# Last prompt tile and sample merged as one unit of 192 moving tokens, and the order of the query lane changed at its tile boundaries

## Chip, cores and metric

The kernel runs on one core of one Trainium2 chip. The metric is the device time of one execution in microseconds; the time of a kernel is the median of its timed runs. The profile comes from one more execution, recorded by the hardware profiler.

## What is computed

One layer of a streaming encoder for a prompt of 1024 tokens and a sample of 64, with shared float32 weights and D = 1024. Three branches (forgetting attention "fox", a convolution module, attention into a memory) each give 512 features a token. The part that matters here is what follows them:

```python
gates = sigmoid((rmsnorm(x) @ w_in)[..., OFF_G:].reshape(N, T, 3, 1024))
o_conv = silu(layernorm(y)) @ w_conv_o            # y: depthwise convolution
merged = gates[:, :, 0] * (fox @ w_fox_o) + gates[:, :, 1] * o_conv + gates[:, :, 2] * (mem @ w_mem_o)
x = x + merged @ w_out
x = x + peer(rmsnorm(x))

def peer(h):      # 8 heads, 2 x 128 keys a head, 16384 experts
    q = (h @ w_q).reshape(B, 8, 2, 128)
    s1, s2 = q[:, :, 0] . keys1, q[:, :, 1] . keys2
    # 16 best sums of a head choose 16 experts: rows u[idx] and v[idx]
    return sum(softmax(top) * gelu(h . u[idx]) * v[idx])
```

## The kernel before

Tokens are worked on in nine tiles: eight of 128 prompt tokens and the sample's 64. The program is written by hand for each engine, in its order; semaphores join the engines. Tile 0 of the prompt goes ahead of the others: its experts' rows are gathered (POOL issues the gathers) and summed (DVE) while the other eight tiles are still being merged. Two functions are touched.

**`opening`** (L1722) does the gated merge of the other eight tiles. Its work is 24 units: three branches in the order memory, convolution, fox (`PAIRS`), and in each the tiles 1 to 8; tile 8 is the sample, with 64 rows. A unit has two halves of 512 columns. For each half PE makes the gate logits (`unit_logits` L2047: eight products over k, with the tile's tokens of `x_T` as the stationary side and 512 weight columns moving, L2058) and the branch's product (`unit_product` L2061: four such products, L2072). Each float32 product runs as two instructions. ACT makes the sigmoid (`unit_gates` L2191), DVE multiplies and adds what the earlier branches gave (`gated_unit` L2442), and SP stores the half in the DRAM tensor `m`, the sample's last half twice, as rows 64 to 127 repeat rows 0 to 63. Around them:
- SP's queue loads x of unit u + 2 when the logits of unit u are done (`load_xT` L1834; two buffers, even and odd units), the convolution rows, and what is to be added (`load_before` L1846).
- The weight columns of a branch are two chunks (halves). ACT's queue asks for those of the next branch at the end of one, each when the last logits that read the old chunk are done (`next_columns` L2270, issue L2275; `BRANCH_ENDS`, units 7 and 15). To that end the first logits of units 7 and 15 are made one unit ahead.
- In the convolution branch a tile is turned to rows one unit ahead (`turn_conv` L2076), gets its statistics and norm on DVE and its root on ACT, is turned back (`turn_normed` L2089) and goes through the silu on ACT into one of four buffers.
- DVE's own stream at this time is tile 0's row sums, one step a gathered row (a dot product with a u row, a weighted sum of a v row). Where the units' pieces stand in the orders of DVE and ACT is planned: `UNIT_US`, `STEP_US` and `CHAIN_US` estimate when a unit ends, and `unit_step(u)` turns that into a step (`units_of`, ACT L2255, DVE L2495).
- In units 17 to 22 PE, ACT and DVE also prepare the lane's first tile (`ahead`): its merged rows are turned, projected, get residual and norm, and its first four queries are made.

**`experts`** (L2550) takes the tiles in the order `prompt_tile`, with the sample at position SHORT = 3 and the last prompt tile at position NE = 7. The lane (`front`, PE L2915, ACT L3139, DVE L3495) is a loop over the tiles' heads. For each head R: PE makes the query (`query` L2882, 16 instructions of 256 columns at L2896), ACT copies it (`keep_query` L3094), PE turns it (`turn_query`) and ACT copies that (`keep_turned`), PE makes the scores (`score`, L2912), ACT copies them out (`keep_scores` L3106) into a held buffer or into one of two staging buffers that are stored to DRAM (`store_side` L3120). Within the eight heads of a tile stands the preparation of the next tile t + 1:
- SP loads its merged rows (`load_merged` L2693); PE turns them (`turn_merged` L2855, at L2865) and ACT copies them into `mT` (`keep_merged` L3073); PE makes the out-projection (`project_out` L2868).
- DVE adds the residual (L3410); ACT makes square and root at the seventh head (`square` L3077, root L3083); DVE makes the scale (L3415) and the normed rows `h2` (L3419).
- PE turns these (`turn_h2` L2876, at L2879) and ACT copies them (`keep_h2` L3085, at L3092); the first query of tile t + 1 waits for that.

The order on PE at a tile's last head is query(R), score(R-1), turn_query(R), turn_h2(t+1); on ACT at the seventh head keep_query, store_side, keep_scores, square, keep_turned, and at the eighth keep_query, store_side, keep_scores, keep_turned, keep_h2:

```python
                    turn_query(R)
                    if t < NE and R == NH * (t + 1) - 1:
                        turn_h2(t + 1)
```

Behind the lane comes the table: PE turns blocks of 128 u rows and multiplies them with all tokens of some tiles (`turn_block` L2936, with a negative identity in a product at L2947 that takes the upper half off). ACT makes that negative identity at the head of its `table` (L3200), after the last scores are copied (`upper_h` at R == HEADS - 3 makes the first halves of the tokens). After the table come gathered rows of the last tiles to the end. All through lane, table and tail DVE works on gathered rows (dots L3445, sums L3481), which POOL's gathers bring in a few buffers in turn.

## Time and profile before

| | |
|---|---|
| three timed runs, median (lowest to highest) | 3507.59 us (3506.28 to 3515.86) |
| profiled execution, its own time | 3508.75 us |
| its span in the trace | 3506.9 us |
| granted TensorE clock, mean over the span | 0.977 |
| PE, weight loads of PE (PEld) busy | 3239.3 us (92%), 2078.5 us (59%) |
| DVE, ACT, POOL busy | 2894.3 us (83%), 1658.8 us (47%), 2079.1 us (59%) |
| HBM traffic over the span | 340 GB/s |

PE is TensorE's matmuls, PEld its weight loads (they may run beside PE), DVE is VectorE, ACT ScalarE, POOL GpSimd, SP SyncE; a q behind the name is the engine's sequencer. Idle time of an engine that does not set the pace costs nothing, and a busy share is a mean over stages with different limits: opening's units (716 to 1267 us), lane (to 1670), table (to 2600) and the rest. A released-by in the trace names the event that came last before an instruction ran. "issue" is time for which the profile shows no wait.

### The profile page before, as it was taken

What the parts mean: (1) busy time and instruction counts of PE and PEld (TensorE: products, weight loads), DVE (VectorE), ACT (ScalarE), POOL (GpSimd) and SP (SyncE); (2) the same over time, 40 slices, a digit from 0 to 9 for tenths busy, and PEclk for the clock granted to TensorE, in tenths of its full rate; (3) what the DMA queues carried; (4) which work ended last, traced back from release to release, by engine and by line L of the source; (5) the groups of instructions that cost most, each with busy time, mean ns of one, the idle gap of its engine ahead of it and who ended that gap; (6) DMA issues with size and microseconds to landing.
All of it is one profiled execution on the core that took longest, in us unless ns stands there. A gap on an engine that the chain in (4) does not pass through costs nothing.

```text
span 3506.9 us, 46288 instructions
## 1 busy us (share of the span) xinstructions
PE 3239.3 (92%) x13367; PEld 2078.5 (59%) x13367; DVE 2894.3 (83%) x6811; ACT 1658.8 (47%) x3853; POOL 2079.1 (59%) x1825
## 2 busy tenths in 40 slices
PE   9999899999999989999899999999957788889987
...
GB/s 224 134 60 141 134 188 159 251 371 316 377 347 377 353 339 392 362 380 365 393 410 410 403 402 398 406 404 400 404 381 386 398 410 410 410 393 409 409 409 325
DMA packets 426506, 1195.90 MB, mean 341 GB/s; under 512 B 64674, under 2 KB 138870, under 8 KB 425487
## 3 DMA queue, kind: packets, MB, share of 16 engines
...
q8 instruction: 110, 1.80, 0.2%
...
HBM read 1113.44 MB, written 79.34 MB: 340 GB/s over the span
## 4 chain that ended last, share of the span: by engine, by line
PE 29%; DMA 22%; DVE 19%; issue 8%; POOL 5%; ACT 1%; ACTq 0%; DVEq 0%; SPq 0%; POOLq 0%
PE open_sums_ps L2058 8%; DMA late_v_rows<-in_peer_v,late_kept_idx 8%; DMA late_spare_rows<-in_peer_v,late_kept_idx 6%; DVE late_x L3481 6%; PE open_h_T_ps L2072 4%; DVE late_u_rows L3445 3%; PE open_h_T_ps L2872 3%; PE open_q_and_scores_ps L2896 3%; DMA late_u_rows<-in_peer_v,late_kept_idx 2%; PE open_sums_ps L2896 2%; POOL late_u_rows L2802 2%; PE open_rows_ps L3043 2%; DMA table_sample_rows<-in_peer_v,table_twin_idx 2%; POOL late_v_rows L2823 1%; PE open_sums_ps L1979 1%
## 5 line engine op out<-in xcount | busy, mean ns | idle before, releaser
L2802 POOL DMA_INDIRECT late_u_rows<-in_peer_u,late_kept_idx x320 | 481.9, 1506 | 211.4 <-DVE late_dots L3445 175.6
L3445 DVE CUSTOM_DVE_ANT_0 late_u_rows<-late_u_rows,open_rows_ps 128x1024 f32<-128x1024 f32 x432 | 522.3, 1209 | 30.1 <-DMA late_u_rows<-in_peer_u,table_twin_idx 15.5
L2823 POOL DMA_INDIRECT late_v_rows<-in_peer_v,late_kept_idx x448 | 429.5, 959 | 176.5 <-issue 125.3
L3481 DVE SCALAR_TENSOR_TENSOR late_x<-late_v_rows,late_weights,late_x 128x1024 f32<-128x1024 f32 x368 | 471.8, 1282 | 24.3 <-DMA late_v_rows<-in_peer_v,late_kept_idx 16.9
L2965 PE MATMUL open_q_and_scores_ps<-table_h_T_upper,table_u_T_upper 128*128 128x512 f32 x1024 | 424.8, 415 | 0.0
L2965 PE MATMUL open_q_and_scores_ps<-table_h_T_lower,table_u_T_upper 128*128 128x512 f32 x1024 | 402.6, 393 | 0.0
L2965 PE MATMUL open_q_and_scores_ps<-table_h_T_upper,table_u_T_lower 128*128 128x512 f32 x1024 | 402.2, 393 | 0.0
L1952 POOL DMA_INDIRECT open_u_rows<-in_peer_u,late_expert_idx x144 | 201.3, 1398 | 255.5 <-DVE late_dots L2404 141.1
L2823 POOL DMA_INDIRECT late_spare_rows<-in_peer_v,late_kept_idx x256 | 240.4, 939 | 122.7 <-issue 50.7
L3180 ACT ACTIVATE table_u_T_lower<-open_h_T_ps 128x512 fp32r<-128x512 f32 x256 | 152.5, 596 | 201.6 <-PE open_h_T_ps L2949 200.5
L3176 ACT ACTIVATE table_u_T_upper<-open_h_T_ps 128x512 fp32r<-128x512 f32 x256 | 152.4, 595 | 196.7 <-PE open_h_T_ps L2943 195.1
L3254 ACT ACTIVATE table_diag<-identity,table_weights 128x128 f32<-128x128 f32 x512 | 176.1, 393 | 131.3 <-PE open_sums_ps L3043 112.6
L2965 PEld LDWEIGHTS open_q_and_scores_ps<-table_h_T_upper,table_u_T_lower 128*128 128x128 f32 x1024 | 193.1, 189 | 43.9
L2965 PEld LDWEIGHTS open_q_and_scores_ps<-table_h_T_lower,table_u_T_upper 128*128 128x128 f32 x1024 | 194.5, 190 | 32.1
L2965 PEld LDWEIGHTS open_q_and_scores_ps<-table_h_T_upper,table_u_T_upper 128*128 128x128 f32 x1024 | 194.6, 190 | 30.5
L2424 DVE SCALAR_TENSOR_TENSOR late_x<-open_v_rows,late_weights,late_x 128x1024 f32<-128x1024 f32 x144 | 184.7, 1282 | 32.5 <-issue 27.3
L1214 POOL TENSOR_SCALAR attn_probs<-attn_probs,attn_row_scale 128x256 f32<-128x256 f32 (+2 forms) x68 | 95.9, 1416 | 169.7 <-DVE attn_row_scale L1333 169.6
L499 POOL TENSOR_TENSOR front_w_lower<-front_w_raw,front_w_upper 128x512 fp32r<-128x512 f32 x59 | 88.8, 1523 | 175.9 <-ACT front_w_upper L738 175.1
L2404 DVE CUSTOM_DVE_ANT_0 open_u_rows<-open_u_rows,open_rows_ps 128x1024 f32<-128x1024 f32 x144 | 174.4, 1211 | 20.6 <-DMA open_u_rows<-in_peer_u,late_expert_idx 20.3
L3232 ACT ACTIVATE table_apart<-open_h_T_ps,table_less_lane 128x512 bf16<-128x512 f32 x128 | 87.9, 687 | 207.1 <-PE open_h_T_ps L3006 206.2
L1938 POOL DMA_INDIRECT open_v_rows<-in_peer_v,late_expert_idx x144 | 139.7, 970 | 71.3 <-DVE late_x L2424 35.6
L914 DVE SCALAR_TENSOR_TENSOR front_x_and_conv_y<-front_conv_input_T,front_conv_taps,front_x_and_conv_y 128x1118 f32<-128x1118 f32 x114 | 168.8, 1481 | 1.8
...
## 6 DMA issues: line engine op xcount, KB each, us to landing
table_u_block<-in_peer_u SPq DMA_DIRECT2D x128, 512.0 KB, 7.7
...
```

The source lines that it names most:

```text
L914: ins = dve.scalar_tensor_tensor(yj, a[:, k:k + CONV_OUT], taps[:, j, k:k + 1], yj, ALU.mult, ALU.add)
L1952: pool.indirect_dma_start(O.u[b][:], None, io["peer_u"][0], bass.IndirectOffsetOnAxis(ap=rows_of(n), axis=0)).then_inc(s_u[b], 16)
L2058: ins = pe.matmul(pSums[0:rows, h, :], x_T(u)[:, k, 0:rows], columns(j, k), start=(k == 0), stop=(k == KC - 1))
L2404: dve.tensor_tensor_reduce(row[:], row[:], h2_rows, 1.0, 0.0, ALU.mult, ALU.add, dots[:, n % COLS:n % COLS + 1]).then_inc(s_dot, 1)
L2424: dve.scalar_tensor_tensor(rows_summed(m)[:], O.v[b][:], wt[:, m % COLS:m % COLS + 1], rows_summed(m)[:], ALU.mult, ALU.add).then_inc(s_vs ...
L2802: pool.indirect_dma_start(u[k % U_RING][:], None, io["peer_u"][0], bass.IndirectOffsetOnAxis(ap=rows_of(n), axis=0)).then_inc(s_u[k % U_RI ...
L2823: pool.indirect_dma_start(slot[:], None, io["peer_v"][0], bass.IndirectOffsetOnAxis(ap=rows_of(m), axis=0)).then_inc(arrived, 16)
L2896: ins = pe.matmul(query_bank(R)[:, 0:2 * NK], rows_T[:, k, :], columns[:, k, :], start=(k == 0), stop=(k == KC - 1))
L2965: ins = pe.matmul(pQS[:, b % 2, 0:TABLE_COLS], us[b % 2][:, k, :], hs[:, k, :], start=(k == 0 and i == 0), stop=(k == KC - 1 and i == 2))
L3254: act.activation(diag[k % DIAGS][:, 0:rows], twins[:] if rows == SAM else c.ident[:], ACT.Copy, scale=weight_of(m)).then_inc(s_diag, 1)
L3445: dve.tensor_tensor_reduce(u[k % U_RING][:], u[k % U_RING][:], h2_rows, 1.0, 0.0, ALU.mult, ALU.add, dots[:, n % COLS:n % COLS + 1]).then_ ...
L3481: dve.scalar_tensor_tensor(rows[:], slot[:], weight_of(m), rows[:], ALU.mult, ALU.add).then_inc(s_vsum, 1)
```

## The change

**Units.** In each branch the last two units (tile 7 of 128 tokens and the sample of 64) are made together as four quarters of 256 columns. The weights are now the stationary side (128 x 128) and the 192 tokens of both tiles move; a quarter is two blocks of 128 columns, each with eight products for the logits and four for the branch's product. The results are therefore by feature (128 features x 192 tokens) and go to a new DRAM tensor `m_wide`. The quarters keep the numbers (u, h) of the two units they stand for. x of both tiles is loaded by halves of k into the two buffers: unit 7's buffer k 0 to 3, unit 8's k 4 to 7. Behind the first branch's pair, x of both next units is loaded after the pair's last logits; behind the second one, unit 16's x is still asked for at unit 14, into another place. In the convolution branch both tiles must be through the silu before the first wide product, into columns of `memT`; the second one is turned, normed and turned back one unit earlier than it was. The planner's constants are set anew.

**Lane.** The tiles at positions SHORT and NE are loaded by feature from `m_wide` straight into `mT`, without turn_merged and keep_merged. On PE turn_h2 moves ahead of the previous score and of turn_query; on ACT the square of the next tile moves ahead of the query copy of the same head, and keep_h2 ahead of the score copy. The negative identity is made in the lane, at R == HEADS - 3, no longer at the table's head.

The diff, cut to its core:

```diff
@@ -1683,8 +1683,11 @@
-UNIT_US, STEP_US, UNIT_AT, PROJECT_US = 20.7, 3.95, 9.0, 14.5
-CHAIN_US = {**{u: 0.8 for u in range(NT - 1, 2 * NT - 1)}, 17: 1.3, 18: PROJECT_US + 7.5, 19: 4.7, 20: 5.4, 21: 5.4, 22: 0.7}
+WIDE = P + SAM
+QUARTER, WIDE_KS = 2 * WIDE, 4
+UNIT_US, STEP_US, UNIT_AT, PROJECT_US = 20.7, 3.75, 9.0, 14.5
+CHAIN_US = {**{u: 0.8 for u in range(NT - 1, 2 * NT - 1)}, 6: -2.0, 7: -7.2, 14: -1.2, 15: -7.2,
+            17: 1.3, 18: PROJECT_US + 7.5, 19: 4.7, 20: 5.4, 21: 5.4, 22: -4.3, 23: -5.0}
@@ -1716,6 +1719,37 @@
 UNIT_OF = {unit_step(u): u for u in range(UNITS_OPEN)}
+def wide(u):
+    return u % NT >= NT - 2
+def gates_step(u, h):
+    if h == 0:
+        return unit_step(u) - (4 if u in BRANCH_ENDS else 3)
+    return unit_step(u) - (1 if wide(u) and u + 1 not in BRANCH_ENDS else 2)
+CONV_UNITS = range(NT, 2 * NT)
+GATES_OF = {}
+for u_ in range(UNITS_OPEN):
+    for h_ in range(2):
+        GATES_OF.setdefault(gates_step(u_, h_), []).append((u_, h_))
+def conv_step(v, back):
+    return unit_step(v - 1) - back - (v == CONV_UNITS[-1])
+def silu_step(v):
+    return unit_step(v - 1) + (-2 if v == CONV_UNITS[-1] else 1)
@@ -1788,6 +1822,27 @@
+    def quarter(u, h):
+        return 2 * (u % NT - (NT - 2)) + h
+    def wide_x(u, k):
+        first = u - u % NT + NT - 2
+        flat = x_T(first + k // WIDE_KS).rearrange("p k t -> p (k t)")
+        return flat[:, k % WIDE_KS * WIDE:(k % WIDE_KS + 1) * WIDE]
+    def x_loads(u):
+        return 16 * sum(2 if wide(v) else 1 for v in range(u % 2, u + 1, 2))
+    def gated_shape(u):
+        return (P, QUARTER) if wide(u) else (unit(u)[2], BANK)
@@ -1833,7 +1888,13 @@
         def load_xT(u):
             t, rows = unit(u)[1:]
-            sp.dma_start(x_T(u)[:, :, 0:rows], scr["xT"][t, :, :, 0:rows]).then_inc(s_xT[u % 2], 16)
+            if not wide(u):
+                sp.dma_start(x_T(u)[:, :, 0:rows], scr["xT"][t, :, :, 0:rows]).then_inc(s_xT[u % 2], 16)
+                return
+            ks = slice(u % 2 * WIDE_KS, (u % 2 + 1) * WIDE_KS)
+            both = x_T(u).rearrange("p k t -> p (k t)")[:, 0:WIDE_KS * WIDE].rearrange("p (k t) -> p k t", k=WIDE_KS)
+            for t, at, n in ((NT - 1, 0, P), (NT, P, SAM)):
+                sp.dma_start(both[:, :, at:at + n], scr["xT"][t, :, ks, 0:n]).then_inc(s_xT[u % 2], 16)
@@ -1889,7 +1953,9 @@
             sp.wait_ge(s_ulog, 2 * u + 2)
-            if u + 2 < UNITS_OPEN:
+            if u % NT == NT - 1 and u + 1 < UNITS_OPEN and u + 1 != (len(PAIRS) - 1) * NT:
+                load_xT(u + 1)
+            if u + 2 < UNITS_OPEN and (u % NT != NT - 2 or u + 2 == (len(PAIRS) - 1) * NT):
                 load_xT(u + 2)
@@ -1916,12 +1982,13 @@
-                sp.dma_start(scr["m"][t - 1, 0:rows, cols], O.gated[ring][0:rows, :]).then_inc(s_mst[ring], 16)
-                if u + 1 == UNITS_OPEN:
-                    sp.dma_start(scr["m"][t - 1, rows:P, cols], O.gated[ring][0:rows, :]).then_inc(s_mst[ring], 16)
+                if wide(u):
+                    q = quarter(u, h)
+                    sp.dma_start(wide_rows[:, 2 * q:2 * q + 2, :].rearrange("p n t -> p (n t)"), O.gated[ring][:, 0:QUARTER]).then_inc(s_mst[ring], 16)
...
+                    sp.dma_start(scr["m"][t - 1, 0:rows, cols], O.gated[ring][0:rows, :]).then_inc(s_mst[ring], 16)
@@ -2047,11 +2114,23 @@
         def unit_logits(u, h):
...
             if h == 0:
-                pe.wait_ge(s_xT[u % 2], 16 * (u // 2 + 1))
+                pe.wait_ge(s_xT[u % 2], x_loads(u))
...
                 pe.wait_ge(s_sck, KEPT[6])
+            if wide(u):
+                q = quarter(u, h)
+                j = chunk_of(u, q // 2)
+                for i in range(2):
+                    at = q % 2 * 2 * P + i * P
+                    for k in range(KC):
+                        if q == i == 0 and k == WIDE_KS:
+                            pe.wait_ge(s_xT[1], x_loads(u + 1))
+                        ins = pe.matmul(pSums[:, h, i * WIDE:(i + 1) * WIDE], columns(j, k)[:, at:at + P], wide_x(u, k),
+                                        start=(k == 0), stop=(k == KC - 1), skip_group_check=True)
+                ins.then_inc(s_ulog, 1)
+                return
@@ -2063,11 +2142,20 @@
             if br == 2:
-                pe.wait_ge(s_silu, u - NT + 2)
+                pe.wait_ge(s_silu, NT + 1 if wide(u) else u - NT + 2)
...
                 pe.wait_ge(s_sck, KEPT[3 if h else 7])
+            if wide(u):
+                tokens = wide_conv if br == 2 else (L.memT if br else L.foxT)[:, :, (NT - 1) * P:(NT - 1) * P + WIDE]
+                for i in range(2):
+                    at = (2 * quarter(u, h) + i) * P
+                    for k in range(BK):
+                        ins = pe.matmul(pH[:, h, i * WIDE:(i + 1) * WIDE], L.w_branch[name].buf[:, k, at:at + P], tokens[:, k, :],
+                                        start=(k == 0), stop=(k == BK - 1), skip_group_check=True)
+                ins.then_inc(s_uprod, 1)
+                return
@@ -2131,13 +2219,15 @@
                 unit_logits(u, 0)
-            if follows:
+            if follows and u + 1 != CONV_UNITS[-1]:
...
             unit_logits(u, 1)
+            if u + 1 == CONV_UNITS[-1]:
+                turn_normed(u + 1)
@@ -2152,8 +2242,10 @@
             unit_product(u, 1)
-            if follows:
+            if follows and u + 1 != CONV_UNITS[-1]:
                 turn_normed(u + 1)
+            if u + 2 == CONV_UNITS[-1]:
+                turn_conv(u + 2)
@@ -2206,8 +2298,11 @@
         def silu_conv(u):
...
             act.wait_ge(s_ynT, u - NT + 2)
+            dst = conv_rows[u % CONV_RING][:, :, 0:rows]
+            if wide(u):
+                dst = wide_conv[:, :, P:WIDE] if u == CONV_UNITS[-1] else wide_conv[:, :, 0:P]
             for k in range(BK):
-                ins = act.activation(conv_rows[u % CONV_RING][:, k, 0:rows], pS[:, 0, k * P:k * P + rows], ACT.Silu,
+                ins = act.activation(dst[:, k, :], pS[:, 0, k * P:k * P + rows], ACT.Silu,
@@ -2253,19 +2348,16 @@
         def units_of(n):
-            if n + 2 in UNIT_OF and NT <= UNIT_OF[n + 2] + 1 < 2 * NT:
-                root_conv(UNIT_OF[n + 2] + 1)
-            if UNIT_OF.get(n + 5) in BRANCH_ENDS:
-                unit_gates(UNIT_OF[n + 5], 0)
-                next_columns(UNIT_OF[n + 5], 0)
...
-            if n - 1 in UNIT_OF and NT <= UNIT_OF[n - 1] + 1 < 2 * NT:
-                silu_conv(UNIT_OF[n - 1] + 1)
+            for v in CONV_UNITS:
+                if n == conv_step(v, 2):
+                    root_conv(v)
+            for u, h in GATES_OF.get(n, ()):
+                unit_gates(u, h)
+                if u in BRANCH_ENDS:
+                    next_columns(u, h)
+            for v in CONV_UNITS:
+                if n == silu_step(v):
+                    silu_conv(v)
@@ -2689,10 +2783,28 @@
     def units_at(units, steps, n):
...
+    def by_features(t):
+        return t in (SHORT, NE)
+    def merged_loads(t):
+        return 16 * (t + (t >= SHORT))
+    def turned_until(t):
+        return sum(not by_features(o) for o in range(t + 1))
     def sync(sp):
         def load_merged(t):
             sp.wait_ge(s_hturn, t)
-            sp.dma_start(h2[:], scr["m"][NE if t == SHORT else prompt_tile(t)]).then_inc(s_m, 16)
+            if t == SHORT:
+                for k in range(2):
+                    sp.dma_start(mT[:, :, k * SAM:(k + 1) * SAM], scr["m_wide"][:, :, P:WIDE]).then_inc(s_m, 16)
+            elif t == NE:
+                sp.dma_start(mT[:], scr["m_wide"][:, :, 0:P]).then_inc(s_m, 16)
+            else:
+                sp.dma_start(h2[:], scr["m"][prompt_tile(t)]).then_inc(s_m, 16)
@@ -2866,8 +2978,11 @@
         def project_out(t, i):
-            if i == 0:
-                pe.wait_ge(s_mT, t + 1)
+            if i == 0 and by_features(t):
+                pe.wait_ge(s_m, merged_loads(t))
+                pe.wait_ge(s_hT, t)
+            elif i == 0:
+                pe.wait_ge(s_mT, turned_until(t))
@@ -2919,16 +3034,16 @@
                     query(R)
+                    if t < NE and R == NH * (t + 1) - 1:
+                        turn_h2(t + 1)
...
                     if t < NE:
-                        if h == merged_at:
+                        if h == merged_at and not by_features(t + 1):
...
                     turn_query(R)
-                    if t < NE and R == NH * (t + 1) - 1:
-                        turn_h2(t + 1)
@@ -3141,20 +3256,21 @@
                     R = NH * t + h + (FIRST_KEPT if t == 0 else 0)
+                    if t < NE and h == (3 if t == 0 else 6):
+                        square(t + 1)
...
                         store_side(R - 2)
+                    if t < NE and R == NH * (t + 1) - 1:
+                        keep_h2(t + 1)
...
                         keep_scores(R - 1)
-                    if t < NE and h == (0 if t == 0 else 1):
+                    if t < NE and h == (0 if t == 0 else 1) and not by_features(t + 1):
                         keep_merged(t + 1)
-                    if t < NE and h == (3 if t == 0 else 6):
-                        square(t + 1)
                     keep_turned(R)
-                    if t < NE and R == NH * (t + 1) - 1:
-                        keep_h2(t + 1)
...
                         upper_h()
+                        act.activation(B.minus[:], c.ident[:], ACT.Copy, scale=-1.0).then_inc(s_const.sem, 1)
@@ -3197,7 +3313,6 @@
             act.wait_ge(s_outp, NE + 1)
-            act.activation(B.minus[:], c.ident[:], ACT.Copy, scale=-1.0).then_inc(s_const.sem, 1)
```

Not shown: sigmoid, multiply and add, and the load of what is to be added, take the shapes of `gated_shape` where they took (rows, 512); DVE's `units_of` puts statistics and norm at `conv_step(v, 3)` and `conv_step(v, 2)`; `turn_merged` and `keep_merged` count their loads and copies by `merged_loads` and `turned_until`.

## Rows read from the trace of the kernel before

**Rows 1.** Windows, all engines: busy us (instructions), granted clock, DMA share, GB/s
```profile
716.00:1267.00 551.00, 540.79 (x1354) 240.63 (x1353) 460.56 (x869) 184.07 (x253) 328.59 (x275) 0.99 0.96 355
1267.00:1670.00 403.00, 374.53 (x1656) 282.97 (x1656) 345.41 (x653) 133.84 (x286) 267.50 (x241) 0.97 0.97 371
1670.00:2600.00 930.00, 891.58 (x4353) 727.62 (x4354) 899.56 (x2166) 507.57 (x1374) 662.76 (x524) 0.98 1.02 400
2600.00:3507.00 907.00, 755.66 (x2700) 334.61 (x2699) 718.46 (x2255) 478.68 (x983) 596.42 (x621) 0.96 1.00 397
```

**Rows 2.** Timeline of PE, end of the table: start, us, what, [idle before <- releaser]
```profile
2599.80 3.65 PE L3043 MATMUL open_sums_ps<-late_v_rows,table_diag 128*64 128x512 f32 x4 [18.70 <-DMA late_v_rows<-in_peer_v,table_twin_idx]
```

**Rows 3.** Waits, 716 to 1277 us: us in total, times, longest
```profile
DVE open_gated L2447 <- PE open_h_T_ps L2072: 33.8, 9, 12.7
```

**Rows 4.** Waits, 1277 to 1640 us
```profile
DVE late_x_scale L3415 <- ACT late_x_root L3083: 20.2, 4, 5.8
...
DVE late_x_scale_kept L3415 <- ACT late_x_root L3083: 12.7, 3, 5.3
```

**Rows 5.** Chain of waits, end of branch one: start, us, what
```profile
839.80 20.74 PE open_sums_ps L2058 x48
```

**Rows 6.** Chain of waits, one tile of the lane
```profile
1429.45 0.44 PE open_q_and_scores_ps L2912 x4
1429.89 0.87 PE open_h_T_ps L2865 x8
...
1430.98 3.46 PE open_q_and_scores_ps L2896 x16
```

**Rows 7.** Groups by line and form, PE's weight loads: busy us, mean ns
```profile
L2058 PEld LDWEIGHTS open_sums_ps<-open_weight_columns,open_x_T 128*128 128x128 f32 x288 | 54.2, 191 | 64.0 <-issue 64.0
```

**Rows 8.** Timeline of ACT, end of branch one, its DMA issues
```profile
875.10 1.34 ACTq L2275 DMA_DIRECT2D open_weight_columns<-in_w_in  x3
```

**Rows 9.** Timeline of PE, last pieces of the next branches' second chunks
```profile
898.89 1.13 PE L2058 MATMUL open_sums_ps<-open_weight_columns,late_h 128*128 128x512 f32 x2 [1.06 <-DMA open_weight_columns<-in_w_in]
...
1074.50 1.70 PE L2058 MATMUL open_sums_ps<-open_weight_columns,w_mem_o 128*128 128x512 f32 x2 [0.82 <-DMA open_weight_columns<-in_w_in]
```

**Rows 10.** Tile open_x_T: its loads
```profile
DMA to landing us min/median/max: 4.4/7.2/10.5
```

**Rows 11.** Timeline, end of branch three
```profile
1252.69 8.62 SPq L1544 DMA_DIRECT2D late_w_q_high<-in_peer_w_q  x8
...
1259.36 7.03 PE L2072 MATMUL open_h_T_ps<-w_fox_o,fox_T 128*64 128x512 f32 x16
...
1269.60 5.31 PE L2896 MATMUL open_q_and_scores_ps<-late_w_q_high,late_h_T 128*128 128x256 f32 x16 [3.21 <-issue]
...
1276.93 1.06 PE L2865 MATMUL open_h_T_ps<-identity,late_first_merged 128*128 128x128 f32 x8 [2.02 <-DVE open_gated L2447]
```

**Rows 12.** Timeline and chain, first and last boundary of the lane
```profile
1300.28 3.62 PE L2896 MATMUL open_sums_ps<-late_w_q_high,late_h_T 128*128 128x256 f32 x16
...
1309.11 1.97 PE L2879 MATMUL open_h_T_ps<-identity,late_h 128*128 128x128 f32 x8 [4.30 <-DVE late_h L3419]
...
1312.19 6.21 PE open_q_and_scores_ps L2896 x16
...
1614.49 1.22 DVE L3410 TENSOR_TENSOR late_tile_sum<-open_h_T_ps,late_tile_sum 128x1024 f32<-128x1024 f32 x1
...
1618.24 0.20 ACT L3259 ACTIVATE late_gelu<-late_dots 128x4 f32<-128x4 f32 x1
...
1622.13 3.62 PE L2896 MATMUL open_sums_ps<-late_w_q_high,late_table_h_T 128*128 128x256 f32 x16
...
1630.59 3.72 PE L2896 MATMUL open_q_and_scores_ps<-late_w_q_low,late_table_h_T 128*128 128x256 f32 x16 [1.11 <-ACT late_table_h_T L3092]
```

**Rows 13.** Timeline, start of the table
```profile
1673.48 0.38 ACT L3118 ACTIVATE late_side_stage<-open_q_and_scores_ps 128x256 f32<-128x256 f32 x1 [3.72 <-DMA scr_side<-late_side_stage]
...
1674.69 1.11 PE L2943 MATMUL open_h_T_ps<-identity,table_u_block 128*128 128x128 f32 x4 [5.00 <-ACT table_minus_identity L3200]
```

45 lines of the change are left out of this document (23 added, 22 removed).

## The prediction

> **What bounds the kernel now.** I read the stretches first [rows 1]. The columns to see are the busy times of PE and DVE and the moved GB/s. From 716 to 1267 us (the opening's 24 units) PE is busy 541 of 551 us while DVE has 90 us free: PE sets the pace. From 1267 to 1670 (the lane) PE has 28 us free and DVE 58: a chain that runs PE, ACT, DVE in turn sets it. From 1670 to 2600 (the table) DVE is busy 900 of 930 and PE 892, so both are near their end; from 2600 on neither is, and 397 GB/s of gathered rows are. The end of the table settles which of the two is late there: PE's first sum over gathered rows waits 18.7 us for its row [rows 2]. So the row stream (POOL, DMA, DVE) is the later one at 2600, and a saving on PE before 1670 is worth at the end only what it lets DVE start earlier. DVE can be let go earlier: in the opening it waits for a unit's product, 33.8 us in nine times [rows 3], and in the lane for the root of the squares, 32.9 us in seven times [rows 4].
>
> **The wide units.** A narrow unit is 24 float32 products of 512 columns, two instructions each. The chain of waits shows 48 of them in 20.74 us, 429 ns each [rows 5]: 20.6 us a unit, and as much for the sample's unit, whose 64 tokens are the stationary side. Two units are 41.2 us. The changed pair has four quarters of 16 x 2 logits and 8 x 2 product instructions, 192 columns each. The trace has no such shape; its neighbours are 256 columns at 216 ns and 128 columns at 110 ns [rows 6], both 0.84 to 0.86 ns a column, both with fresh weights for each instruction. 192 columns are 161 ns by that (ends: 161, and 191, the duration of one weight load [rows 7]; I take 161, since in the 128-column row loads follow each other at 110 ns). A quarter is 32 x 0.161 = 5.15 us of logits and 2.58 us of product, four are 30.9 us: **10.3 us less for each of three branches**.
>
> Not all of it arrives. At the ends of branches one and two the second column chunk of the next branch is asked for when the pair's last logits are done, at 875.10 [rows 8]; its last piece starts PE's last pair of products at 898.89 [rows 9], 24 us later; at the second end 1074.50 is the like. In between PE had two products of a unit, two turns of 0.44 and two stretches of logits, 3 x 6.87 + 0.88 = 21.5 us; now the products take 5.15 and the sum is 19.8. The stall takes the difference: 1.7 us are lost each time, 8.6 remain (10.3 if the pieces come earlier by as much). At the first end, x of the next unit is now loaded only after those same logits, 5.6 us before its use; such a load lands in 4.4 to 10.5 us, median 7.2 [rows 10], and it and its successor travel beside the chunk. Price 0 to 5 us; I take 3, as 1 MB more at the rows' 355 GB/s is 2.9 us. The second end has that x early, but its two convolution tiles must be ready before the first wide product: turn, statistics, norm and turn back get two quarters, 10.3 us, for two of DVE's steps of 4 us. Price 0 to 3, taken 1. At the third end PE waits for the 4 MB of high query weights, asked for from 1252.69 on, in use at 1269.60, 3.2 us after the last product [rows 11]; if their 16.9 us run from the third quarter of logits, 6.9 of 10.3 remain, if they run from the fourth, 8.6; I take 7.7. The last gated half was behind the 16th row's dot, and PE waited 2.0 us for it at 1276.93 [rows 11]; the new step puts it ahead of that dot: 2.0 won. The first chunk has 16.3 instead of 21.5 us until its use, by the same counting; price 0 to 2, taken 0.
> Opening: 5.6 + 7.6 + 7.7 + 2.0 = **22.9 us**. Sigmoids, multiplies and stores of 384 columns for 512 hide beside PE; the sample's store in two copies goes.
>
> **The lane.** A tile boundary runs from the end of the eighth query to the next tile's first. The first is 1303.74 to 1312.19, with PE 4.3 us waiting for normed rows; the last 1625.59 to 1630.59 [rows 12]; the seven sum to 36.2 us. In each ACT comes to the square behind a query copy and a score copy, the latter waiting for a side store to leave its buffer, and DVE stands up to 5.8 us for the root [rows 4]. With the square first, it needs only the residual: at the last boundary DVE's residual ended at 1615.7 and ACT was free at 1618.4 [rows 12]; square, table load and root are 1.05 + 1.28 + 0.29 = 2.6 us, so the root is there at 1621.1, about when DVE comes for it (5.8 before it got it), and before the query to be copied ends. Then PE turns the normed rows straight after the query, 0.87 us; score and turned query (0.66) run under ACT's copy of 1.03; the next query starts 2.05 us after the last. Six boundaries at 2.05 and the first, whose tile has only four heads, at 3.45: 15.8, **saved 20.5**. After the first and longest gap the next query took 6.21 us instead of 3.46 [rows 6, 12], the granted clock being lower after the idle (the lane's mean is 0.97 [rows 1]); a shorter gap gives back 0 to 2.75, I take 2. Tiles three and seven skip eight transposes, 0.87 us each [rows 6]: 1.7; ACT's copies of them were hidden. Their loads in 256-byte and 512-byte pieces have some 12 us until the projection: nothing, at most 2 if they land late. Lane: **24.2 us**.
>
> **The table's start.** PE waits 5.0 us for the negative identity, which sits behind a score copy that waits 3.7 us [rows 13]. It moves into the lane, but the first upper copy stays behind the same score copy, and PE needs that next: 1 us won, bounds 0 and 5. Table and tail keep their work and bytes; they only start earlier.
>
> **Does DVE follow?** It must lose 22.9 of 90 idle us in the opening and about 25 of 58 in the lane; left are 12% and 9% idle, where the table shows 3%. So yes, though with little to spare. Sum: 22.9 + 24.2 + 1 = 48 us. The profiled execution took 3508.75 us (span 3506.9), 1.2 above the median; 3508.75 - 48 = **3461 us**.
>
> **Rivals.**
> *The row stream doesn't follow.* For: table and tail are DVE's and the DMA's, the lane's rows move at 371 GB/s beside 400 later, and each ring holds three or four rows. Against: in the opening POOL waits on DVE, not DVE on rows. Then the opening gives only DVE's longest wait, 12.7 us [rows 3], and the lane half of 24: 3508.75 - 25 = 3484 us.
> *The edits don't bind.* Roots come earlier, but the residual's place in DVE's order becomes the wait, and the wide pairs' time goes into chunks and x at both ends. The worst prices above leave 1.6 + 3.6 + 6.9 = 12.1 of the opening; if the lane gives nothing either, and these 12 only lengthen the 18.7 us that PE is early by at the table's end [rows 2], 3508 us.
> *Slower: normed rows late.* Turn-back now stands ahead of the previous score on PE, and its copy ahead of the score copy on ACT. If DVE's norm ends late, score, query turn and side store queue behind it. Each us of lateness counts seven times. With the opening won, a boundary must grow from its mean 5.2 to over 10 us, norms ending some 8 us after the eighth query (the first tile's ended 5 after); at 10.5 us it is 3508.75 - 22.9 + 37 = 3523 us. Against: the root's wait goes, and DVE arrives before it in all seven.
> *Slower: weight loads show.* If a 191 ns load stood bare ahead of every instruction, a 192-column one would cost 352 ns, a pair 67.6 us for 41.2, and three branches 79 more: 3508.75 + 79 - 24 = 3564 us. The 128-column rows at 110 ns [rows 6] leave it little. The Trainium skill, "TensorE: Matmul & The Clock Gate", Part 3, The mechanism, says just this: a weight load overlaps a running product only when their row groups differ, and here all use the full array. By that rule the sum would be 3564; the trace does not agree, as its loads of 191 ns vanish behind pitches of 110 and 216.
>
> **How the numbers follow.** Forecast 0.62. Row stream 0.21, edits without effect 0.07, norms late 0.07, bare loads 0.03. About 0.3% (10.5 us) is what a measurement of this kernel tells from no change. Faster by more: 0.62 + 0.21 = 0.83; within: 0.07; slower: 0.10. Range: down by the bounds not taken, 3 (x) + 1 (convolution) + 0.9 (query weights) + 3.4 (both stalls) + 1.4 (first boundary) + 0.75 (clock) + 4 (identity), and 3 by which DVE's last norm gains more than PE's boundary (5.8 against 3), 17 in all, to 3443; up through the row stream's 3484 to 3495, where the 191 ns end (4 x 48 x 0.03 x 3 = 17) adds to part of that loss. The forecast's own range is 3445 to 3478.
>
> **What would show it.** Right: 192-column instructions at 161 ns; four quarters in 31 us; a stall at both chunk ends 1 to 3 us longer; boundaries near 2 us; no wait of DVE for the root; the table starting some 47 us earlier and ending as much earlier. Wrong: a pitch near 191 or above; PE waiting for x, for the second convolution tile, or for normed rows; or a table that starts 47 us earlier and ends only 25 earlier, with DVE waiting on rows.

## The result, and the profile after

The changed kernel takes 3487.43 us (median of six runs), the kernel before 3510.35 us in the same comparison: ratio 0.994 (95% interval 0.9929 to 0.995), and 0.9931 (0.9917 to 0.9944) in a second comparison. Faster by 23 us, where 48 were forecast. The profiled execution took 3482.99 us, the lowest of its six; by the two profiles' spans (3506.9 and 3481.1) the difference is 25.8 us. The page of the changed kernel, span and busy times:

```profile
span 3481.1 us, 46835 instructions
...
PE 3211.1 (92%) x13639; PEld 2122.7 (61%) x13639; DVE 2895.3 (83%) x6811; ACT 1654.2 (48%) x3850; POOL 2080.8 (60%) x1825
```

The same stretches as [rows 1], with the same columns:

```profile
716.00:1267.00 551.00, 524.81 (x1683) 297.30 (x1682) 468.82 (x893) 182.76 (x254) 338.55 (x286) 0.97 0.98 365
1267.00:1670.00 403.00, 377.46 (x1672) 285.13 (x1671) 362.97 (x667) 140.28 (x305) 280.41 (x246) 0.97 1.00 381
1670.00:2600.00 930.00, 884.29 (x4310) 716.02 (x4308) 883.49 (x2154) 502.34 (x1362) 653.09 (x520) 0.98 1.02 401
2600.00:3507.00 907.00, 747.28 (x2672) 331.85 (x2671) 707.10 (x2231) 473.08 (x973) 584.80 (x609) 0.96 0.97 385
```

The column that I had read past is the last but one. The DMA share was 0.96 and 0.97 in opening and lane before, is 0.98 and 1.00 now, and 1.02 in the table in both kernels (the share counts the time of packets, and comes out a little above 1 at its highest). DVE had room in opening and lane, and the change makes room on PE; the DMA engines had some five per cent.

Points of the timeline of the kernel before: the first product of branch two; ACT's first request for the columns of branch three, that branch's first logits, a late piece of its columns and its first product; the lane's last query and the table's first product of tokens.

```profile
899.86 7.03 PE L2072 MATMUL open_h_T_ps<-w_conv_o,mem_T 128*128 128x512 f32 x16
...
1035.94 3.78 ACTq L2275 DMA_DIRECT2D open_weight_columns<-in_w_in  x8
...
1057.16 10.57 PE L2058 MATMUL open_sums_ps<-open_weight_columns,w_mem_o 128*128 128x512 f32 x24
...
1072.55 1.13 PE L2058 MATMUL open_sums_ps<-open_weight_columns,w_mem_o 128*128 128x512 f32 x2 [0.79 <-DMA open_weight_columns<-in_w_in]
...
1075.99 8.20 PE L2072 MATMUL open_h_T_ps<-w_fox_o,fox_T 128*128 128x512 f32 x16
...
1663.97 3.62 PE L2896 MATMUL open_sums_ps<-late_w_q_high,late_table_h_T 128*128 128x256 f32 x16
...
1679.41 0.63 PE L2965 MATMUL open_q_and_scores_ps<-table_h_T_upper,table_u_T_upper 128*128 128x512 f32 x1
```

The same engine of the changed kernel at the three branch ends:

```profile
841.84 1.57 PE L2130 MATMUL open_sums_ps<-open_x_T,open_weight_columns 128*128 128x192 f32 x8 [1.44 <-DMA open_x_T<-scr_xT]
...
877.73 9.21 PE L2137 MATMUL open_sums_ps<-open_weight_columns,late_h 128*128 128x512 f32 x16 [4.84 <-DMA late_h<-scr_xT]
...
894.07 7.03 PE L2160 MATMUL open_h_T_ps<-w_conv_o,mem_T 128*128 128x512 f32 x16
...
1035.79 5.36 PE L2155 MATMUL open_h_T_ps<-mem_T,w_conv_o 128*128 128x192 f32 x32
...
1040.99 5.31 PE L2137 MATMUL open_sums_ps<-open_weight_columns,w_mem_o 128*128 128x512 f32 x12
...
1063.81 1.13 PE L2137 MATMUL open_sums_ps<-open_weight_columns,w_mem_o 128*128 128x512 f32 x2 [0.82 <-DMA open_weight_columns<-in_w_in]
1065.77 1.64 PE L2137 MATMUL open_sums_ps<-open_weight_columns,w_mem_o 128*128 128x512 f32 x2 [0.84 <-DMA open_weight_columns<-in_w_in]
...
1067.20 8.26 PE L2160 MATMUL open_h_T_ps<-w_fox_o,fox_T 128*128 128x512 f32 x16
...
1256.77 5.69 PE L3011 MATMUL open_q_and_scores_ps<-late_w_q_high,late_h_T 128*128 128x256 f32 x16 [8.95 <-issue]
...
1262.29 1.04 PE L2977 MATMUL open_h_T_ps<-identity,late_first_merged 128*128 128x128 f32 x8
```

The three ends, in order. First: two waits for x (1.44 at 841.84, 4.84 at 877.73) and a slow stretch of logits behind the second; the first product of branch two comes 5.8 us earlier (forecast 5.6). Second: the pair ends 16.2 us earlier (1040.99 for 1057.16, the next logits' start), but the next branch's columns let its first product start only 8.8 us earlier, so 3.0 more (forecast 7.6): from the next branch's first logits to its first product 26.2 us pass, before 18.8. The last pieces of the columns (256 KB each) come 1.95 us apart in both kernels (1063.81 and 1065.77; 1072.55 and 1074.50 [rows 9]). Third: the last product ends at 1247.8 and PE waits 8.95 us for the high query weights, where before it waited 3.21 [rows 11]: 12.8 earlier in all, 4.0 more (forecast 7.7). The gated half no longer stops the first turn, 1.8 more. The 32 instructions of 192 columns at 1035.79 take 5.20 us until the next ones start, 162 ns each.

When the two halves of columns (ACT's queue) and the query weights (SP's) were asked for:

```profile
1025.60 4.01 ACTq L2367 DMA_DIRECT2D open_weight_columns<-in_w_in  x8
...
1036.21 1.79 ACTq L2367 DMA_DIRECT2D open_weight_columns<-in_w_in  x2
...
1237.45 7.08 SPq L1544 DMA_DIRECT2D late_w_q_high<-in_peer_w_q  x8
```

The lane and the table's start, on PE:

```profile
1290.54 1.09 PE L2994 MATMUL open_h_T_ps<-identity,late_h 128*128 128x128 f32 x8 [1.31 <-DVE late_h L3534]
...
1292.75 3.72 PE L3011 MATMUL open_q_and_scores_ps<-late_w_q_high,late_h_T 128*128 128x256 f32 x16 [0.45 <-ACT late_h_T L3207]
...
1322.47 5.28 PE L3011 MATMUL open_q_and_scores_ps<-late_w_q_low,late_h_T 128*128 128x256 f32 x16 [2.42 <-DMA late_w_q_low<-in_peer_w_q]
...
1344.74 1.04 PE L2994 MATMUL open_h_T_ps<-identity,late_h 128*128 128x128 f32 x8
...
1346.89 3.72 PE L3011 MATMUL open_q_and_scores_ps<-late_w_q_low,late_h_T 128*128 128x256 f32 x16 [0.45 <-ACT late_h_T L3207]
...
1367.02 6.90 PE L2987 MATMUL open_h_T_ps<-late_w_out,late_merged_T 128*128 128x512 f32 x12 [7.23 <-DMA late_merged_T<-scr_m_wide]
...
1639.38 5.31 PE L3011 MATMUL open_sums_ps<-late_w_q_high,late_table_h_T 128*128 128x256 f32 x16
...
1652.31 0.80 PE L3064 MATMUL open_h_T_ps<-table_u_T_upper,table_minus_identity 128*128 128x512 f32 x1 [5.09 <-ACT table_u_T_upper L3292]
...
1655.23 0.63 PE L3080 MATMUL open_q_and_scores_ps<-table_h_T_upper,table_u_T_upper 128*128 128x512 f32 x1
```

and what DVE waited for the root (waits from 1277 to 1640 us; [rows 4] had 32.9 us):

```profile
DVE late_x_scale L3530 <- ACT late_x_root L3198: 3.0, 3, 1.3
...
DVE late_x_scale_kept L3530 <- ACT late_x_root L3198: 2.7, 2, 1.7
```

All boundaries but the first are 2.15 us from query to query, as at 1346.89; the first is 3.68, as forecast 3.45. DVE's wait for the root is 5.7 us. But PE waits 2.42 us for low query weights, and 7.23 us for the sample's merged columns. The last query is 24.6 us earlier than before, the first table product 24.2, the end 25.8. These sizes are of one profile of each kernel; those of the second profile of the changed kernel (after_again, below) differ by several us at single waits.

### The profile page after: what moved, and what is told of

Read it like the earlier page. It is cut to its first block, busy times and chain, and to the rows that moved or that the text cites. A ratio compares the mean times of both kernels' runs of the same rounds, so it can differ in the third digit from the quotient of the medians.

```text
span 3481.1 us, 46835 instructions
## 1 busy us (share of the span) xinstructions
PE 3211.1 (92%) x13639; PEld 2122.7 (61%) x13639; DVE 2895.3 (83%) x6811; ACT 1654.2 (48%) x3850; POOL 2080.8 (60%) x1825
## 4 chain that ended last, share of the span: by engine, by line
PE 27%; DMA 24%; DVE 18%; issue 8%; POOL 5%; ACT 1%; SPq 0%; ACTq 0%; DVEq 0%; POOLq 0%
DMA late_v_rows<-in_peer_v,late_kept_idx 9%; PE open_sums_ps L2137 6%; DMA late_spare_rows<-in_peer_v,late_kept_idx 6%; DVE late_x L3596 5%; DVE late_u_rows L3560 3%; PE open_h_T_ps L2160 3%; DMA late_u_rows<-in_peer_v,late_kept_idx 3%; PE open_h_T_ps L2987 3%; PE open_q_and_scores_ps L3011 2%; POOL late_u_rows L2914 2%; PE open_rows_ps L3158 2%; PE open_sums_ps L3011 2%; PE open_sums_ps L2130 1%; DMA table_sample_rows<-in_peer_v,table_twin_idx 1%; PE open_sums_ps L2046 1%
## 5 line engine op out<-in xcount | busy, mean ns | idle before, releaser
L3560 DVE CUSTOM_DVE_ANT_0 late_u_rows<-late_u_rows,open_rows_ps 128x1024 f32<-128x1024 f32 x432 | 522.3, 1209 | 22.2 <-DMA late_u_rows<-in_peer_u,table_twin_idx 10.7
L2496 DVE CUSTOM_DVE_ANT_0 open_u_rows<-open_u_rows,open_rows_ps 128x1024 f32<-128x1024 f32 x144 | 174.4, 1211 | 19.4 <-DMA open_u_rows<-in_peer_u,late_expert_idx 19.3
```

Of the source, the lines that this page charges most:

```text
L2496: dve.tensor_tensor_reduce(row[:], row[:], h2_rows, 1.0, 0.0, ALU.mult, ALU.add, dots[:, n % COLS:n % COLS + 1]).then_inc(s_dot, 1)
L3560: dve.tensor_tensor_reduce(u[k % U_RING][:], u[k % U_RING][:], h2_rows, 1.0, 0.0, ALU.mult, ALU.add, dots[:, n % COLS:n % COLS + 1]).then_ ...
```

## The experiments

All ratios are against the kernel before. "Table" is the start of the table's first product in that run's profile, "rest" the time from there to the end of its span.

| run | ratio, 95% interval | table | rest |
|---|---|---|---|
| before | | 1679.4 | 1827.5 |
| changed | 0.994 (0.9929 to 0.995) | 1655.2 | 1825.9 |
| after_again | 0.9931 (0.9917 to 0.9944) | 1655.6 | 1826.4 |
| lane_only | 0.9935 (0.9923 to 0.9948) | 1663.3 | 1823.8 |
| units_only | 0.9958 (0.9945 to 0.9971) | 1671.2 | 1829.6 |
| early_merged | 0.9932 (0.992 to 0.9945) | 1648.6 | 1828.1 |
| early_columns | 0.9927 (0.9912 to 0.9941) | 1659.7 | 1826.2 |
| half_loads | 0.9882 (0.9863 to 0.9901) | 1639.9 | 1830.2 |
| long_pieces | 0.9904 (0.9886 to 0.9922) | 1649.8 | 1830.9 |
| identity_back | 0.9941 (0.9923 to 0.996) | 1661.8 | 1827.6 |
| scores_later | 0.9928 (0.9915 to 0.9942) | 1647.7 | 1830.7 |
| rows_wait | 0.9925 (0.9911 to 0.9939) | 1656.3 | 1828.9 |
| all_three | 0.9927 (0.9913 to 0.9941) | 1642.1 | 1833.4 |
| rows_wait_before | 1.0018 (1.0009 to 1.0028) | 1686.9 | 1828.6 |

The rest is 1824 to 1833 us while the table's start moves over 47 us. So the row stream follows in the main, and the 25 us that are missing were lost before the table. It seems not to follow in full once the table starts earlier than in the changed kernel: the five earliest starts (1639.9 to 1649.8) have rests of 1828.1 to 1833.4, and of the 5.4 to 15.3 us that they are earlier 0.4 to 11.0 arrive at the end.

Each profile is one execution; those of the changed kernel, early_merged, scores_later and all_three are the fastest of their runs, so the ratios decide and not the single table times.

**lane_only**, the kernel before with the lane's new order alone:

```diff
                     query(R)
+                    if t < NE and R == NH * (t + 1) - 1:
+                        turn_h2(t + 1)
...
+                    if t < NE and h == (3 if t == 0 else 6):
+                        square(t + 1)
                     keep_query(R)
...
+                    if t < NE and R == NH * (t + 1) - 1:
+                        keep_h2(t + 1)
```

> The kernel before with the new order of the lane alone (turn_h2, square and keep_h2 moved; narrow units, old loads, the negative identity where it was). Late loads (what the change did not win went into waits for four weight and row loads, and the end follows PE's start of the table): the seven tile boundaries sink from 36.2 to about 17 us, the first query of the second tile loses its lower clock (2.5 us), perhaps 0 to 3 us go to the low query weights; the table's first products start about 20 us earlier and the end comes about 20 us earlier, 3490 us, ratio 0.994. Row stream (the end is set by gathered rows, whatever PE does before the table): the boundaries sink as much, but the end comes at most 10 us earlier, ratio 0.997 or more.

Two lines of its PE, the first boundary and the first low query:

```profile
1308.97 3.72 PE L2896 MATMUL open_q_and_scores_ps<-late_w_q_high,late_h_T 128*128 128x256 f32 x16 [0.45 <-ACT late_h_T L3092]
...
1338.22 5.41 PE L2896 MATMUL open_q_and_scores_ps<-late_w_q_low,late_h_T 128*128 128x256 f32 x16 [1.94 <-DMA late_w_q_low<-in_peer_w_q]
```

The order gives 22 us by the medians (3510.6 to 3488.6), about as much as the whole change. From the lane's first turn (1278.4) to the table's first product it takes 384.9 us for 402.5, and the boundaries sum to 16.7 us (forecast about 17). The low weights cost a wait of 1.94 us and a low clock (5.41 us for 3.46), 3.9 in all, where 0 to 3 were expected.

**units_only**, the changed kernel with the old order and the identity at the table's head:

```diff
-                    if t < NE and R == NH * (t + 1) - 1:
-                        turn_h2(t + 1)
                     if R > FIRST_KEPT:
                         score(R - 1)
...
+            act.activation(B.minus[:], c.ident[:], ACT.Copy, scale=-1.0).then_inc(s_const.sem, 1)
```

> The changed kernel with the old order of the lane and the negative identity at the table's head: wide units and loads by feature alone. Late loads: 14.6 us are won until the lane's first turn as in the changed kernel; the load of the sample's merged columns is again in the way (7 to 9 us lost), boundaries as before; the table starts 5 to 8 us earlier and the end comes as much earlier, about 3503 us, ratio 0.998. If the sample's load is late only because the new order brings PE to it sooner, nothing is lost there and the ratio is 0.996. Row stream: ratio 0.998 to 1.0, whatever the table's start.

Its three loads into mT, DVE's wait for the root just before them, and POOL's next gather:

```profile
DMA to landing us min/median/max: 4.1/4.7/4.8
...
1350.55 0.16 DVE L3530 RECIPROCAL late_x_scale_kept<-late_x_root 128x1 f32<-128x1 f32 x1 [2.74 <-ACT late_x_root L3198]
...
1354.05 1.81 POOL L2914 DMA_INDIRECT late_u_rows<-in_peer_u,late_expert_idx  x1 [4.07 <-DVE late_dots L3560]
```

0.9958, 13 us, and PE did not wait for the sample's columns. That is not because PE came later: from the asking (1353.2) PE took 13.8 us to the projection (1367.0), and in the changed kernel it was ready 14.0 us after the asking (1345.8 to 1359.8), no earlier. The load itself landed in at most 4.8 us; in the changed kernel the second one took 20.6. With the old order DVE stands for the root just before these loads, and POOL, which waits for DVE's dot, starts no gather between 1349.0 and 1354.1; with the new order DVE doesn't stand, and POOL starts seven gathers from 1346.0 to 1353.8. So the wait that the new order removed seems to have kept the gathers away from this load; no run holds them back there alone. The opening gave 11.4 us (first turn at 1265.56); PE waited 14.57 us for the high query weights. 13 and 22 us would be 35 and are 23: 9 of the 12 that are missing are the sample's columns, late only with both parts in.

**early_merged**, the sample's columns asked for when mT is free:

```diff
-            sp.wait_ge(s_hturn, t)
+            if by_features(t):
+                sp.wait_ge(s_outp, t)
+            else:
+                sp.wait_ge(s_hturn, t)
```

> The changed kernel, but the loads of merged columns straight into mT are asked for when the projection that last read mT is done (some 10 us earlier), not when the normed rows are turned. Late loads: PE's wait of 7.2 us before the sample tile's projection and the low clock after it (1.6 us) go, the table's first products start 8 to 9 us earlier than in the changed kernel and the end as much: ratio 0.9915. Row stream: the wait goes, the table starts earlier, but the end stays where the changed kernel has it, ratio 0.994.

PE's wait is gone, and from the lane's first turn to the table 383.8 us pass for 392.9: 9.2 us, as both theories had it. This profile's opening was 2.5 us longer and its rest 2.2 us longer, so 4.4 us arrive at the end. The median shows less: 0.9932, which can't be told from the changed kernel's two ratios, where 0.9915 was forecast. The forecast was missed, and where the lane's gain went in the other runs is not shown.

**early_columns**, the first half of columns and of high query weights asked for a quarter earlier:

```diff
-                if u in BRANCH_ENDS:
-                    next_columns(u, h)
+                if u + 1 in BRANCH_ENDS and h == 1:
+                    next_columns(u + 1, 0)
+                elif u in BRANCH_ENDS and h == 1:
+                    next_columns(u, 1)
...
-                sp.wait_ge(s_ulog, 2 * u + 1)
+                sp.wait_ge(s_ulog, 2 * u)
                 L.w_q[1].load(sp, range(0, KC // 2))
```

> The changed kernel, but the first half of the next weight columns is asked for when the second quarter's logits are done, not the third's (both branch ends, and the high query weights' first half at the third). Late loads: at the second end the last piece lands some 5 us earlier and the first product of branch three starts 5 us earlier; at the third end the 9 us wait for query weights shrinks to 3 to 5; nothing at the first end, where x is what is waited for; the table starts some 8 to 10 us earlier than in the changed kernel, less what the low query weights take back, and the end follows: ratio 0.9915 to 0.993. If the 4 MB are limited by their share of the memory's bandwidth among the gathers rather than by when they are asked for, the landing moves by less than 2 us and the ratio is 0.994. Row stream: the products move, the end does not, ratio 0.994.

ACT and PE at the second end:

```profile
1020.74 5.48 ACTq L2369 DMA_DIRECT2D open_weight_columns<-in_w_in  x8
...
1026.25 1.28 ACT L2305 ACT_TABLE_LOAD   x1 [5.03 <-issue]
...
1046.18 9.63 PE L2137 MATMUL open_sums_ps<-open_weight_columns,w_mem_o 128*128 128x512 f32 x22
...
1065.80 7.03 PE L2160 MATMUL open_h_T_ps<-w_fox_o,fox_T 128*128 128x512 f32 x16
```

It did not separate the theories. The columns were asked for 4.9 us earlier, but issuing them held ACT's silu of the sample back (5.03 us), PE's pair ended 5.2 us later, and the second half was asked for later. The first product of branch three moved by 1.4 us. SP came to the query weights no earlier than in other runs, behind two stores, and PE waited 16.9 us for them.

**half_loads**, half of the third branch's columns and of the high query weights not fetched (old columns, and k 0 to 3 again, in their place):

```diff
-                act.dma_start(columns(j, k), io["w_in"][0][k * P:(k + 1) * P, C_G + n * BANK:C_G + (n + 1) * BANK]).then_inc(chunk_signal(j, k), 16)
+                some = 8 if u + 1 == 2 * NT and k >= KC // 2 else BANK
+                act.dma_start(columns(j, k)[:, 0:some], io["w_in"][0][k * P:(k + 1) * P, C_G + n * BANK:C_G + n * BANK + some]).then_inc(chunk_signal(j, k), 16)
...
-            if u + 1 == UNITS_OPEN:
-                L.w_q[1].load(sp, range(KC // 2, KC))
```

> The changed kernel, which leaves out half of two loads: of the weight columns at the end of branch two and of the high query weights, the rows of k 4 to 7 are not fetched (the old columns, and k 0 to 3 once more, stand in), 2 MB each; every instruction of PE, ACT and DVE stays. Late loads, limited by the bytes that the DMA engines move: the stall before the first product of branch three sinks from 12.5 to 3 us or less, so that product starts 9 to 12 us earlier than in the changed kernel; the wait for high query weights sinks from 9 (the other runs: 13 to 17) to 3 us or less; the table's first products start about 18 us earlier than in the changed kernel, at 1637, and the end is 1827 us behind them as in all runs so far, 3465 us, ratio 0.987. Row stream: the waits go, but the end comes less than 5 us earlier than in the changed kernel, ratio 0.9925 or more.

```profile
1059.62 7.03 PE L2158 MATMUL open_h_T_ps<-w_fox_o,fox_T 128*128 128x512 f32 x16
...
1245.58 5.14 PE L3011 MATMUL open_q_and_scores_ps<-late_w_q_high,late_h_T 128*128 128x256 f32 x16 [7.35 <-issue]
```

With 4 MB less the third branch starts 7.6 us earlier than in the changed kernel, the query on high weights 11.2 us, the table 15.3 us and the end 11.0 us; the median is 15.6 us lower than the changed kernel's first one and 13.4 lower than its second. So these loads are what the opening's gain went into, and most of it arrives at the end. The product was forecast to come 9 to 12 us earlier, and 7.35 us of the query's wait stay, more than I expected: with half the bytes the high weights were in use 14.4 us after they were asked for (1231.17).

**long_pieces**, the prompt tile's 128 columns in 512-byte pieces in place of the sample's 64 columns twice in 256-byte ones:

```diff
-                    sp.dma_start(mT[:, :, k * SAM:(k + 1) * SAM], scr["m_wide"][:, :, P:WIDE]).then_inc(s_m, 16)
+                    sp.dma_start(mT[:, 4 * k:4 * k + 4, :], scr["m_wide"][:, 4 * k:4 * k + 4, 0:P]).then_inc(s_m, 16)
```

> The changed kernel with wrong columns for the sample's tile: instead of the sample's 64 columns twice (two loads with pieces of 256 bytes), the 128 columns of the prompt tile come in two loads of half of k each, pieces of 512 bytes, the same bytes. If the small pieces make this load late: landing within 12 us, PE's wait of 7 us before the projection sinks to 0 to 2 us, the table starts 6 to 9 us earlier than in the changed kernel. If it is late because other loads share the DMA engines then (low query weights, gathers, x of the sample): landing in 17 to 21 us, the wait stays at 5 to 8 us.

The wait on PE, and the landing of the three loads into mT (the sample's two, then the prompt tile's); below it the same landing in the changed kernel:

```profile
1363.22 5.42 PE L2987 MATMUL open_h_T_ps<-late_w_out,late_merged_T 128*128 128x512 f32 x12 [1.08 <-DMA late_merged_T<-scr_m_wide]
...
DMA to landing us min/median/max: 5.3/14.6/15.9
```

```profile
DMA to landing us min/median/max: 6.4/11.3/20.6
```

The sample's second load, asked for at 1348.6, is there at 1363.2, in 14.6 us; in the changed kernel it takes 20.6 (1346.4 to 1367.0). In all six profiles with the small pieces, the new order and this asking it takes 19.0 to 21.5 us, so beside the gathers the small pieces cost some 4 to 7 us. They are not late by themselves: in units_only, with fewer gathers beside them, they landed in 4.8. Both readings hold in part: the prompt tile's load, with pieces of 512 bytes in both kernels, took 15.9 us here and at most 11.3 there. The Trainium skill, "DMA: Bandwidth & Descriptors", Specifications, asks for 512 bytes or more for full rate. The trace agrees in its direction, 14.6 us against 19.0 to 21.5. The median is 9.1 us lower than the changed kernel's first one and 7.0 lower than its second.

**identity_back**, the negative identity at the table's head again:

```diff
                         upper_h()
-                        act.activation(B.minus[:], c.ident[:], ACT.Copy, scale=-1.0).then_inc(s_const.sem, 1)
```

> The changed kernel with the negative identity again at the head of the table. From the last query of the lane to the table's first products 17 us instead of 14.6 to 15.9 (in the runs with the identity in the lane), so the end comes 0 to 2 us later, within the noise of a comparison: ratio 0.994 to 0.995. If the move were worth more, the first turn of rows would be all that PE waits for, 5 us, ratio 0.9955.

From last query to first table product 17.1 us, 15.9 with it moved and the same low clock: 1.3 us (forecast 1). The ratio, 0.9941, doesn't show it.

**scores_later**, early_merged, and the copy of the last scores behind the table's first copies:

```diff
             store_side(HEADS - 2)
-            keep_scores(HEADS - 1)
-            store_side(HEADS - 1)
             yield
...
                 lower(0, half)
+            keep_scores(HEADS - 1)
+            store_side(HEADS - 1)
             yield
```

> The changed kernel with the loads of merged columns asked for early (as in early_merged), and the copy of the last scores, which waits 4.5 us for a side store, put behind the table's first copies of turned rows on ACT. PE's wait of 5.1 to 5.5 us at the table's start sinks to about 1 us: the table's first products start some 4 us earlier than in early_merged, 10 to 13 us earlier than in the changed kernel, and the end follows: 3474 us, ratio 0.990. Row stream: the table starts earlier, the end does not, ratio 0.993.

From last query to first table product 11.4 us for 14.5 in early_merged. But in this run PE waited 18.7 us for the high query weights, so the table starts only 7.6 us earlier than in the changed kernel, and 2.7 of these arrive at the end. The ratio was forecast at 0.990 and is 0.9928: missed.

**rows_wait**, rows held until the high query weights are there. POOL stops at the row where it needs a buffer of the opening, until the last product is done, and then sends a burst. Before, and in the second profile of the changed kernel (POOL's release, PE's query):

```profile
1266.67 0.93 POOL L2802 DMA_INDIRECT late_u_rows<-in_peer_u,late_expert_idx  x1 [15.69 <-PE open_h_T_ps L2072]
```

```profile
1240.98 0.94 POOL L2914 DMA_INDIRECT late_u_rows<-in_peer_u,late_expert_idx  x1 [3.85 <-PE open_h_T_ps L2155]
...
1260.15 5.54 PE L3011 MATMUL open_q_and_scores_ps<-late_w_q_high,late_h_T 128*128 128x256 f32 x16 [19.45 <-issue]
```

Before, the burst starts 14.0 us after the high query weights are asked for (1252.69 [rows 11]), and they are in use 16.9 us after. In the eight profiles with wide units, all bytes and no hold it starts 6.8 to 10.7 us after, and they take 19.3 to 27.0 us. The window from 1235 to 1270 us before, then after: 342 GB/s become 413 while PE waits.

```profile
1235.00:1270.00 35.00, 31.79 (x74) 11.31 (x73) 25.27 (x47) 7.43 (x10) 14.19 (x14) 0.99 0.97 342
```

```profile
1235.00:1270.00 35.00, 26.05 (x132) 22.92 (x132) 26.26 (x60) 6.20 (x10) 15.24 (x17) 0.85 1.03 413
```

```diff
                 pool.wait_ge(done.s_uprod, 2 * UNITS_OPEN)
+                L.w_q[1].wait(pool)
```

> The changed kernel, but POOL holds the gathers that it starts after the opening's last product (seven or more rows in a burst, 512 KB each) until the high query weights have landed, too. Burst theory (these weights are late because the burst now starts 4 to 10 us after they are asked for, not 14 us as before): with the DMA engines to themselves but for the few gathers on their way the weights land within 14 us of being asked for, by 1251; PE's wait sinks from 9 (other runs: 13 to 19) to 2 to 4 us, the lane's first turn comes 6 to 12 us earlier, the table's first products too, and the end as much: ratio 0.991. Plain bandwidth theory (the engines are full anyway, whichever rows come): the weights land when they did, 1257 to 1261, and the ratio stays at 0.994. Row stream: the weights land early, but DVE gets its rows 8 us later and the end stays, ratio 0.994.

```profile
1253.94 5.72 PE L3012 MATMUL open_q_and_scores_ps<-late_w_q_high,late_h_T 128*128 128x256 f32 x16 [12.31 <-issue]
```

The weights were there at 1253.9, 20.1 us after they were asked for, and in all_three, with the same hold, 17.1 us after. Without it seven of the eight profiles took 23.0 to 27.0 us and one, the changed kernel's first, 19.3. By the means, 18.6 and 24.1, the burst costs some 5 us, not the 10 of burst theory; what the rest is stays open. PE waited 5.5 us for the low query weights (2.4 in the changed kernel's first profile), and the table starts no earlier than in the changed kernel. The ratio was forecast at 0.991 and is 0.9925.

**all_three** has the edits of scores_later (with early_merged's) and this hold.

> The changed kernel with the three repairs together: merged columns asked for early, last scores copied later, rows held until the high query weights are there. If each wait is worth what it takes on PE and the end follows the table by 1824 to 1831 us: opening 18 to 20 us won against the kernel before, the sample's wait gone (9), the table's start 4 better; the table's first products at 1636 to 1640, the end at 3463 to 3470, ratio 0.988. Row stream (DVE or the gathers set the end once PE is this early): first products as early, but more than 1832 us from there to the end, ratio 0.990 or more.

```profile
1252.44 6.75 PE L3015 MATMUL open_q_and_scores_ps<-late_w_q_high,late_h_T 128*128 128x256 f32 x16 [6.75 <-issue]
...
1665.51 1.11 PE L3062 MATMUL open_h_T_ps<-identity,table_u_block 128*128 128x128 f32 x4 [5.50 <-DMA table_u_block<-in_peer_u]
```

The table starts 13.2 us earlier than in the changed kernel, but a block of u rows comes 5.5 us late and the rest is 1833.4, the longest; the median is 3483.25 us. The repaired kernels' ratios, 0.9925 to 0.9932, lie beside the changed kernel's second one, 0.9931: none is shown to beat it. For all_three 0.988 had been forecast.

**rows_wait_before** is the kernel before with the hold.

> The kernel before with the same hold on POOL alone. There the burst starts only 14 us after the high query weights are asked for, 3 us before they are used. Burst theory: the weights land 0 to 2 us earlier, DVE gets its rows 3 us later, and the time stays within 0.1%, ratio 0.999 to 1.001. If holding rows back were a gain or loss by itself, it would show here, beyond 0.2%.

There the hold costs 0.2%, more than the 0.1% that were forecast: it gives PE nothing, and DVE gets its rows later (the first turn waits 4.1 us for a gated half).

**after_again** is the changed kernel, unedited.

> The changed kernel once more, on another chip and with another profile, for a comparison with the repairs. Its first profile had the lowest time of six runs. If the release of POOL's burst decides when the high query weights are there: released before 1247, the query on them starts at 1258 to 1262, not at 1257 as in the first profile; the table's first products at 1655 to 1661 and the end 1824 to 1831 us behind them, ratio 0.9935 to 0.995. If the repairs were worth nothing, this run's ratio would be that of the repaired kernels, 0.9925 to 0.993.

Its last opening product ends at 1240.7, 7 us earlier than in the first profile, and all of that is lost at the query weights (19.45 us). The chain is the same as in the first profile, with other sizes: what PE wins before a load it waits at the load. Its ratio is 0.9931, a little below the forecast, and is that of the repaired kernels.

## Why the prediction was wrong

The direction, 0.83 for faster, held, and 3487 lies in the stated range; the size was less than half. The sum of what follows is 24.2 us at the table's start by the two profiles; the median shows 23.

Term by term, forecast and measured:
- Wide units: 161 ns an instruction, measured 162. The rival of bare weight loads is refuted: 191 ns of load do not show in a pitch of 162.
- First end 5.6, measured 5.8, with other parts: x took 8.5 us (waits of 1.4 and 4.8, a low clock of 2.2) instead of 3, and the waits for columns [rows 9] went instead of growing.
- **Second end 7.6, measured 3.0.** The failing step is "the stall takes the difference: 1.7 us". I timed the last piece from the asking of its own half, 24 us. Both halves share one path: from the first half's asking to the first product 40 us pass before (1035.94, ACT's timeline, to 1075.99) and 41.6 after. So a nearer start of the second half does not bring its end nearer: the stall grew by 7.4 us and not by 1.7.
- **Third end 7.7, measured 4.0**: 16.9 us from asking to use became 19.3 (27.0 in the second profile). That gathers now share the time is part of it (17.1 and 20.1 with the gathers held).
- The gated half 2.0, measured 1.8.
- The lane's gain 24.2: boundaries 36.2 to 16.6, so 19.6 (20.5 forecast), two low clocks 4.2 (2), skipped transposes 1.3 (1.7). Mechanism and size were right. **Its losses were priced at 0 to 2 and are 14.5:** the sample's columns 9.0 with the low clock behind them ("nothing, at most 2 if they land late"; the second of its two loads landed 20.6 us after the asking, and in units_only, where the gathers pause, 4.8 at most), the low query weights 4.2 (not priced at all), 1.3 where PE waits for a query copy on ACT (1510.82).
- The table's start 1, measured -0.4: 1.3 won, 1.7 lost to a low clock in the last query.
- The row stream: "does DVE follow" was answered right for the 24 us that were won; whether it would have followed for 48 is not shown, as starts earlier still arrived only in part. Its rival's 3484 us is near the result by chance, since from the changed kernel's table on the rest stayed the same.

The one error behind the bold terms: I asked whether DVE could follow and did not ask it of the DMA engines, whose share stood in [rows 1]. That bytes limit when a load lands is shown for the two loads of half_loads; for the low query weights it is argued, and that every us of the opening is limited by the DMA engines was not tried. Nor was another buffer for unit 8's x.
